# The first down stage of a two-layer block takes the form of the second: eight of eleven blocks of a tile pair by seven products

## The edit

`down0` is built by the code that builds `down1`, with four more pairs of output tiles (`PAIRS * half + j`); it stores its first sums into `fbuf` where `down1` adds to them, and it makes no squares. The token mixing (`tdown0`) is put into `up0`, from its block 5 on, where `up1` begins with block 4; the banks of `up0` are in another order for it. The rotary angles are computed by VectorE in parts after the pairs 1, 2 and 3 of `down0`, in other banks and buffers, and finished after its last pair, with ScalarE's sines behind the stage's own work. GpSimd and the loads follow the same order. In both up stages the splits of mixed tokens now stand between the steps of the convolution. The diff, cut to its core:

```diff
         def down_unit(g):
-            return U0["down1"] + 3 * g
+            return U0[f"down{g // PAIRS}"] + 3 * (g % PAIRS)
+
+        def down_pair(u):
+            return next(((g, u - down_unit(g)) for g in range(2 * PAIRS) if 0 <= u - down_unit(g) < 3), (None, 0))
...
-        DOWN = range(KD // 2)
+        PAIRS = KD // 2
+        DOWN = range(PAIRS)
+
+        def up_bank(half, i):
+            return (0, 2, 4, 6, 0, 2)[i] if half == 0 and i < 6 else 6 if i % 2 else 4
...
         def later_angle(n):
-            return ps[4 + n][:, :]
+            return ps[6 + n][:, :]
 
         def later_turns(n):
-            return fx[:, 9 + n, :]
+            return fx[:, 1 + n, :]
 
...
-        ORDER = ["start", "lat", "attn", "tmix", "mix", "wo", "res1", "up0", "rope", "down0", "tdown", "up1", "down1", "res2",
+        ORDER = ["start", "lat", "attn", "tmix", "mix", "wo", "res1", "tdown0", "up0", "rope", "down0", "tdown1", "up1", "down1", "res2",
...
+            load_rounds(U0["up0"] // RAW + 1, U0["down0"] // RAW, 1)
+            load_around("down0", "up1")
+            load_rounds(-(-U0["up1"] // RAW), U0["down1"] // RAW, 1)
+            load_around("down1", "res2")
...
+            def split_down(name, before, after):
+                split_rounds((before, U0[name] // RAW))
+                for u in range(U0[name] // RAW * RAW, U0[name]):
+                    pool.wait_ge(landed[u % RAW], 16 * (u // RAW + 1 - missing(u)))
+                    split(u, u % RAW, True)
+                for j in DOWN:
+                    g = j + (PAIRS if name == "down1" else 0)
+                    down_quarter_low(g, 0).then_inc(down_raw, 1)
+                    down_quarter_low(g, 3).then_inc(down_raw, 1)
+                    u = down_unit(g) + 2
+                    hi, lo = [w[:, u % SLOTS].rearrange("p k n -> p (k n)")[:, 0:6 * P] for w in (w_hi, w_lo)]
+                    pool.wait_ge(landed[u % RAW], 16 * (u // RAW + 1 - missing(u)))
+                    pool.wait_ge(tail_in, 16 * (g + 1))
+                    pool.wait_ge(*down_product(g, 1))
+                    pool.sem_inc(pool_held, 1)
+                    pool.tensor_scalar(hi, raw[:, u % RAW, 0:6 * P], 1.0, 0.0, ALU.mult, ALU.add).then_inc(hi_ready, 3)
+                    pool.wait_ge(hi_ready, u + 1)
+                    pool.tensor_tensor(lo, raw[:, u % RAW, 0:6 * P], hi.bitcast(F32), ALU.subtract).then_inc(down_tail_part, 1)
+                    down_quarter_low(g, 6).then_inc(split_ready, 3)
+                first = U0[after]
+                for u in range(first, -(-first // RAW) * RAW):
+                    pool.wait_ge(landed[u % RAW], 16 * (u // RAW + 1 - missing(u)))
+                    if u == first:
+                        pool.wait_ge(*down_product(g, 5))
+                    split(u, u % RAW, u > first)
+
+            split_down("down0", after, "up1")
+            split_down("down1", -(-U0["up1"] // RAW), "res2")
...
+                    down_d, rope_d, rope_a = S["down0"]["dve"], S["rope"]["dve"], S["rope"]["act"]
                     for n in range(2):
+                        if n:
+                            pe.wait_ge(down_d.sem, down_d.at(f"f{KD - 1}"))
                         unit(u + n, (u + n) % 2, 4 + n)
+                    pe.wait_ge(rope_a.sem, rope_a.at("abs1"))
...
-                if half == 0:
-                    with pe.Fori(0, 2) as i:
-                        for m2 in range(2):
-                            if m2:
-                                for m in (2, 3):
-                                    pe.wait_ge(a.sem, a.at(f"f{m}", i - 1))
-                            for v in range(3):
-                                c = 3 * m2 + v
-                                pe.wait_ge(split_ready, i * 6 + (U0[name] + c + 1))
-                                for kb in range(8):
-                                    n = 8 * v + kb
-                                    if n >= 2 * HJ:
-                                        break
-                                    m, k = n // HJ, n % HJ
-                                    if m2 == 0 and n == HJ - 1:
-                                        pe.wait_ge(up_d.sem, up_d.at("lo", HJ - 1))
-                                    s = (U0[name] + c) % 2
-                                    mm = split_mm(ps[2 * m2 + m][:, :], w_hi[:, s, kb], w_lo[:, s, kb],
-                                                  f_hi[:, k], f_lo[:, k], k == 0, k == HJ - 1)
-                                mm.then_inc(unit_done, 1)
-                        for m in (0, 1):
-                            pe.wait_ge(a.sem, a.at(f"f{m}", i))
...
+                def down_seven(g, t, out, start=False, stop=False):
+
+                    hi, lo = down_slot(g, t)
+                    if t == 6:
+                        pe.wait_ge(split_ready, down_unit(g) + 3)
+                    elif t in (0, 3):
+                        pe.wait_ge(down_raw, 2 * g + t // 3 + 1)
+                    else:
+                        pe.wait_ge(down_low, 4 * g + {1: 1, 2: 2, 4: 3, 5: 4}[t])
+                    for k in range(4):
+                        x_hi, x_lo = down_tokens(t, k)
+                        mm = split_mm(out, hi[:, k], lo[:, k], x_hi, x_lo, start and k == 0, stop and k == 3, True)
+                    if t < SEVEN - 1:
+                        mm.then_inc(down_done, 1)
+                    else:
+                        mm.then_inc(unit_done, 2)
+
+                def down_rest(g, out, first, start):
+
+                    for k in range(3):
+                        if g == PAIRS * half and first == 0 and k == 2:
+                            pe.wait_ge(up_d.sem, up_d.at("lo", HJ - 1))
+                        s = (g + 1) % 2
+                        mm = split_mm(out, w_hi[:, s, first + k], w_lo[:, s, first + k], f_hi[:, 8 + k], f_lo[:, 8 + k],
+                                      start and k == 0, k == 2, not start)
+                    return mm
+
+                tokens_d = S[f"tdown{half}"]["dve"]
+                pe.wait_ge(tokens_d.sem, tokens_d.total)
+                for j in DOWN:
+                    g = PAIRS * half + j
+                    both, early, late = down_both[:, EARLY_HALF], down_apart[:, EARLY_HALF], down_apart[:, LATE_HALF]
+                    if j:
+                        pe.wait_ge(d.sem, d.at(f"e{2 * j - 1}"))
+                    down_seven(g, 0, both, start=True)
+                    if j:
+                        pe.wait_ge(d.sem, d.at(f"f{2 * j - 2}"))
+                    down_seven(g, 1, late, start=True)
+                    pe.wait_ge(a.sem, a.at(f"k1{j}"))
+                    down_seven(g, 2, both)
+                    down_seven(g, 3, early)
+                    pe.wait_ge(a.sem, a.at(f"k2{j}"))
+                    down_seven(g, 4, both)
+                    pe.wait_ge(a.sem, a.at(f"k5{j}"))
+                    down_seven(g, 5, late)
+                    pe.wait_ge(down_tail_part, g + 1)
+                    down_rest(g, down_apart[:, :], 0, False).then_inc(down_first, 1)
+                    pe.wait_ge(d.sem, d.at(f"u{j}"))
+                    down_seven(g, 6, both, stop=True)
+                    if j:
+                        pe.wait_ge(d.sem, d.at(f"f{2 * j - 1}"))
+                    down_rest(g, down_tail[:, :], 3, True).then_inc(unit_done, 1)
...
-                    for i in range(2):
-                        for m in range(4):
-                            act.wait_ge(unit_done, i * 6 + (U0[name] + 3 * (m // 2) + 2 + m % 2))
-                            a.done(act.activation(fbuf[:, 4 * i + m], ps[m][:, :], ACT.Copy), f"f{m}")
-                            if i == 0 and m == 2:
-                                ra, rd = S["rope"]["act"], S["rope"]["dve"]
-                                act.wait_ge(rd.sem, rd.at("clip1"))
-                                for n in range(2):
-                                    ra.done(act.activation(rope_sin[:, 1 + n, :], later_angle(n), ACT.Sin), f"sin{n}")
-                                for n in range(2):
-                                    ra.done(act.activation(later_turns(n), later_angle(n), ACT.Abs), f"abs{n}")
-                            elif i == 0 and m == 3:
-                                act.wait_ge(rd.sem, rd.at("quarter1"))
-                                for n in range(2):
-                                    ra.done(act.activation(rope_cos[:, 1 + n, :], later_turns(n), ACT.Sin), f"cos{n}")
-                            elif i and m == 0:
-                                split_p(ra, 2)
...
+                    ra, rd, rz = enter(act, "act", "rope", (), "up0")
+                    act.wait_ge(rd.sem, rd.at("clip1"))
+                    for n in range(2):
+                        ra.done(act.activation(rope_sin[:, 1 + n, :], later_angle(n), ACT.Sin), f"sin{n}")
+                    for n in range(2):
+                        ra.done(act.activation(later_turns(n), later_angle(n), ACT.Abs), f"abs{n}")
```

(226 more changed lines are left out.)

452 lines of the change are left out of this document (109 added, 343 removed).

## The program it belongs to

```python
def _rmsnorm(x, g):
    xf = x.astype(jnp.float32)
    y = xf * lax.rsqrt(jnp.mean(xf * xf, axis=-1, keepdims=True) + EPS)
    return (y * g.astype(jnp.float32)).astype(x.dtype)

def _causal_dwconv3(x, w):
    s = x.shape[1]
    xp = jnp.pad(x, ((0, 0), (CONV_WIDTH - 1, 0), (0, 0)))
    return xp[:, 0:s] * w[0] + xp[:, 1:s + 1] * w[1] + xp[:, 2:s + 2] * w[2]
...
def first_block(...):
...
        u2 = _rmsnorm(h, g_ffn_pre[i])
        up = _causal_dwconv3(u2 @ w_ffn_up[i], conv_ffn_w[i]) + b_ffn_conv[i]
        f_gate, f_val = up[..., :D_FF], up[..., D_FF:]
        f = (jax.nn.gelu(f_gate, approximate=True) * f_val) @ w_ffn_down[i]
        h = h + _rmsnorm(f, g_ffn_post[i])
...
def rope_tables(positions, rot_dim):
    inv_freq = ROPE_THETA_2 ** (-jnp.arange(0, rot_dim, 2, dtype=jnp.float32) / rot_dim)
    ang = positions.astype(jnp.float32)[..., None] * inv_freq
    return jnp.cos(ang), jnp.sin(ang)
```

## The kernel as it stood

| | before |
|---|---|
| median of 3 runs | 1671.62 us |
| the profiled execution: its time, its span | 1671.49 us, 1669.7 us |
| TensorE matrix products: busy, number | 1662.3 us (100%), 8130 |
| VectorE busy | 1031.9 us (62%) |
| ScalarE busy | 678.8 us (41%) |
| GpSimd busy | 939.2 us (56%) |
| chain that ended last: TensorE, VectorE | 98%, 1% |
| granted TensorE clock, mean | 0.999 of full speed |

### Profiler output for the unedited kernel

How to read it: one execution, slowest core, us unless ns; L and a number is a source line. 1 busy time by engine, 2 the same in 40 slices (tenths; PEclk the granted TensorE clock), 3 DMA queues, 4 the chain that set the end, 5 groups by cost and what they waited for, 6 DMA issues and landing times.

```text
span 1669.7 us, 22669 instructions
## 1 busy us (share of the span) xinstructions
PE 1662.3 (100%) x8130; PEld 1400.8 (84%) x8130; DVE 1031.9 (62%) x1808; ACT 678.8 (41%) x1308; POOL 939.2 (56%) x587
## 2 busy tenths in 40 slices
PE   9999999999999999999999999999999999999998
PEld 7888899888888889987888888888888888888887
DVE  7876766266642577656668444448667967775244
ACT  5556643253222244345633332323523147765022
POOL 7555545656666665466746565546664663333654
PEclk9999999999999999999999999999999999999999
DMA  6322233323233222423322222222232221111322
GB/s 213 88 63 89 65 113 116 99 89 101 94 108 101 91 98 84 131 89 101 101 76 89 76 89 88 76 82 97 93 109 76 90 97 50 45 51 61 91 98 76
DMA packets 58498, 152.23 MB, mean 91 GB/s; under 512 B 17057, under 2 KB 18721, under 8 KB 58401
## 3 DMA queue, kind: packets, MB, share of 16 engines
q1 hardware_dynamic: 57392, 149.10, 27.7%
q10 hardware_dynamic: 1008, 1.84, 0.3%
HBM read 148.82 MB, written 2.10 MB: 90 GB/s over the span
## 4 chain that ended last, share of the span: by engine, by line
PE 98%; DVE 1%; DMA 0%; ACT 0%; issue 0%; SPq 0%; DVEq 0%; POOLq 0%; POOL 0%
PE bank L1192 29%; PE bank L1194 29%; PE bank L1193 29%; PE bank L2164 1%; PE bank L2007 1%; PE bank L2004 1%; PE bank L2003 1%; PE bank L1722 1%; PE bank L1723 1%; PE bank L1726 1%; PE bank L1387 1%; PE bank L1212 0%; PE bank L1586 0%; PE bank L1583 0%; PE bank L1582 0%; PE bank L1226 0%
## 5 line engine op out<-in xcount | busy, mean ns | idle before, releaser
L1047 POOL TENSOR_TENSOR w_lo<-raw,w_hi 128x1024 fp32r<-128x1024 f32 (+1 forms) x245 | 569.9, 2326 | 20.4
L1045 POOL TENSOR_SCALAR w_hi<-raw 128x1024 fp32r<-128x1024 f32 (+1 forms) x245 | 255.1, 1041 | 572.2 <-issue 437.0
L1192 PE MATMUL bank<-op_hi,w_hi 128*128 128x512 f32 (+1 forms) x916 | 355.0, 388 | 0.5 <-DVE op_lo L3224 0.4
L1194 PE MATMUL bank<-op_hi,w_lo 128*128 128x512 f32 (+1 forms) x916 | 351.8, 384 | 0.0
L1193 PE MATMUL bank<-op_lo,w_hi 128*128 128x512 f32 (+1 forms) x916 | 351.6, 384 | 0.0
L1192 PE MATMUL bank<-r,w_hi 128*128 128x512 f32 (+1 forms) x856 | 332.7, 389 | 0.1
L1194 PE MATMUL bank<-r,w_lo 128*128 128x512 f32 (+1 forms) x856 | 327.3, 382 | 0.0
L1193 PE MATMUL bank<-r,w_hi 128*128 128x512 f32 (+1 forms) x840 | 322.7, 384 | 0.0
L1192 PEld LDWEIGHTS bank<-op_hi,w_hi 128*128 128x128 f32 x916 | 172.4, 188 | 34.3 <-POOL w_lo L1047 0.8
L1194 PEld LDWEIGHTS bank<-op_hi,w_lo 128*128 128x128 f32 x916 | 172.1, 188 | 34.5
L1193 PEld LDWEIGHTS bank<-op_lo,w_hi 128*128 128x128 f32 x916 | 172.3, 188 | 32.2
(11 more groups left out here) (419 smaller groups left out, 2733.2 us busy)
## 6 DMA issues: line engine op xcount, KB each, us to landing
raw<-in_weights SPq DMA_DIRECT2D x259, 512.0 KB, 3.4
raw<-in_weights SPq DMA_DIRECT2D x12, 192.0 KB, 2.9
out<-h SPq DMA_DIRECT2D x8, 256.0 KB, 2.0
h<-in_x SPq DMA_DIRECT2D x3, 512.0 KB, 7.8
raw<-in_weights SPq DMA_DIRECT2D x4, 320.0 KB, 2.9
raw<-in_weights SPq DMA_DIRECT2D x8, 128.0 KB, 2.6
raw<-in_weights SPq DMA_DIRECT2D x6, 160.0 KB, 2.6
cst<-in_consts SPq DMA_DIRECT2D x1, 832.0 KB, 10.7
```

The costliest lines, as they stand in the source:

```text
L1045: pool.tensor_scalar(hi, raw[:, r, at:w], 1.0, 0.0, ALU.mult, ALU.add).then_inc(hi_ready, 1)
L1047: pool.tensor_tensor(lo, raw[:, r, at:w], hi.bitcast(F32), ALU.subtract).then_inc(split_ready, 1)
L1192: pe.matmul(o, ah, bh, start=start, stop=False, skip_group_check=skip)
L1194: return pe.matmul(o, al, bh, start=False, stop=stop, skip_group_check=skip)
```

## A guess before measuring

TensorE was taken to bound the kernel where the change acts; the first down stage was to save 3.2 to 3.6 us with the up stages unchanged, so 1671.6 - 3.5 = 1668.1 us, range 1666.6 to 1670.2 us.

## On the chip

The kernel needs nearly the same time, 0.16% more.

| | before | after |
|---|---|---|
| median | 1670.22 us (20 runs) | 1673.22 us (20 runs) |
| all runs | 1669.92 to 1671.9 us | 1671.23 to 1674.07 us |
| the profiled execution: its time, its span | 1671.49 us, 1669.7 us | 1674.07 us, 1672.3 us |
| ratio, 95% interval | | 1.0016 [1.0009, 1.0023] |

The change makes the kernel slower by 0.16%, some 3 us, where 3.5 us less were forecast. The forecast started from 1671.62 us, the median of three runs; twenty runs of the same kernel have a median of 1670.22 us, so the saving that it expected would have ended near 1666.7 us. The profiled execution after the change is the slowest of its twenty: eight took 1673.78 to 1674.07 us at a mean granted clock of 0.998, eleven 1672.85 to 1673.27 us at 0.999, and one 1671.23 us at 1.000.

What follows compares the result with a forecast made beforehand.

Steps and rivals of the forecast that it cites:

- The arithmetic of TensorE: First down stage: 9% fewer columns in the second stage's form, TensorE wholly busy, 60.27 - 56.67 = 3.6 us saved.
- TensorE's one wait for GpSimd's split: Old first down stage: one wait on a late weight split, 0.1 us idle and a first product of 0.50 us.
- the better of the forecast's two cases: New first down stage: no split late, 3.6 us saved; with one late split, 3.2 us.
- The base: Time of the whole kernel before the change, 1671.6 us, from which the forecast subtracted 3.5 us.
- The step that failed: Up stages: token mixing on VectorE left TensorE without a gap in the second, so both were expected to keep their length.
- The forecast's worst case: First down stage: 1.5 us of delay in each of three pairs makes 1672.5 us, slower by 0.9; slower given 0.07.
- The rival named: Rotary angles delay the sum before TensorE's seventh product, or second up stage's first splits come late; slower given 0.07.
- The rotary angles between the pairs: First down stage: angles put into three pairs delay a sum TensorE needs, 1.5 us each; slower given 0.07.
- The late splits of the second up stage: Start of the second up stage: its first splits come late, no separate size; slower given 0.07.

## Afterwards

### Why the prediction was wrong

**The arithmetic of TensorE was right.** The forecast put the new first down stage at the 56.67 us of the second, 3.2 to 3.6 us less than before, and the kernel at 1668.1 us; it took 1673.22 us. With the token mixing left out the stage took 56.80 us and the kernel 1667.03 us against 1670.3; with the mixing kept and ScalarE's copies moved off the chain it took 56.98 us and 1668.18 us. TensorE's one wait for GpSimd's split in the old stage is gone too, as in the better of the forecast's two cases. The saving exists. The base was 1.4 us too high, since two of its three runs (1671.62 and 1671.78 us) were among the slower ones of this kernel; that moves the end of the forecast and not its sign.

**The step that failed: "The second up stage carries the same token mixing on VectorE, and it left TensorE without a gap ... I expect the up stages to keep their length."** The up stages did keep their length for TensorE, the second to the hundredth and the first within 0.4 us (119.57 against 119.20 from its first product to its end); what was passed over is how late ScalarE and VectorE end them. The two up stages look alike to TensorE, but VectorE enters them differently. It starts the second one at once, 5.6 us after TensorE, having waited 20 us for it:

```profile
529.90 0.70 DVE L3218 TENSOR_TENSOR bank<-bank,fx 128x512 f32<-128x512 f32 x1 [20.24 <-PE bank L1194]
```

In the first it is busy with the norm of the residual when TensorE is already at the blocks. The profile puts the wait of the next line down to TensorE, but the scaling begins as ScalarE's copy of the norm ends (370.99 + 0.60):

```profile
371.67 0.70 DVE L3218 TENSOR_TENSOR bank<-bank,fx 128x512 f32<-128x512 f32 x1 [1.60 <-PE bank L1194]
...
379.84 0.69 DVE L3218 TENSOR_TENSOR bank<-bank,fx 128x512 f32<-128x512 f32 x1
```

(371.67 is the scaling of the first block's first bank, 379.84 that of the second block's.)

TensorE's stage ends at 463.99 and is 119.68 us of work, so 371.67 is about 27 us into it, some 22 us later than in the second stage (an estimate: part of that work is done ahead of the norm). VectorE then catches up at 8.07 us a block (8.17 for the first) against TensorE's 10.88, and gets level only at about 431 us; the 8.1 us for which it waits on TensorE from there to the end are the whole room of the first up stage, and 5.7 us of them stand ahead of the last block.

The change puts more than that into the chain. Eight copies by ScalarE each lengthen a block from 8.07 to 8.55 us: 3.9 us in all. Four mixings each lengthen a block by 1.6 us more: 6.4 us (the splits of the mixed tokens, put between the steps of the convolution, cost nothing). The sums and low parts of the first pair's weights, ahead of the last block, take from 462.91 to 468.10: 5.2 us, 1.1 of them in one sum that took 1.80 us. Together 15.5 us, against 5.7 us of room ahead of that point: by this the last block's scaling comes 9.8 us later, and in the traces it moved by 9.4, from 458.75 to 468.10. As a result the last block's scaling begins 3.6 us after the down stage (468.10 against 464.49), where in the second down stage it begins 1.4 us before it (642.50 against 643.94). In that one, too, ScalarE's copy of the first product comes just in time, ending at 646.51 for a third product at 646.81:

```profile
646.14 0.37 ACT L2679 ACTIVATE fx<-bank 128x256 f32<-128x256 f32 x1
```

So even the stage taken as the model had 0.3 us to spare, and 5 us of lateness came out as waits: TensorE stood still for 0.83 and 3.55 us. The second wait was for that one copy, but the copy alone is not the cause: made some five microseconds earlier, it left TensorE to wait 3.42 us for a later operand, and the kernel took 1673.57 us.

**The clock was not in the sum.** The forecast's worst case was 1.5 us of waiting in each of three pairs, paid once. One wait of 3.55 us cost more than itself: TensorE came back at 1.2 GHz for 5.7 us, which is another 2.4 us. Of the 7.4 us lost in the profiled execution, a third is this. That execution is the slowest of twenty, and a mean granted clock of 0.999 in eleven others and of 1.000 in one (1671.23 us), against its 0.998, suggests that these paid less for the clock; no trace of them shows it.

**The rival named was the wrong one.** The rotary angles between the pairs did nothing: TensorE is idle nowhere in the stage but at its start, and the two kernels that lost that wait (the one without the mixing, the one with the copies moved) kept the angles. The late splits of the second up stage did not come either; that stage is 119.68 us in every trace, although the last of the rotary work makes VectorE begin its first block 10.6 us after TensorE (539.16 against 528.60), where it was 5.6 before.

**The main cause of the measured outcome** is therefore the lateness of the ScalarE and VectorE chain at the end of the first up stage: with the mixing taken out of that stage, and the down stage unchanged, the kernel went from 1673.22 to 1667.03 us, and with eight copies of 0.5 us moved off the chain to 1668.18 us.

### What to carry to other kernels

That a form runs without a gap in one stage says nothing of a twin stage until it is known how late the helping engines enter it: read for each engine when its first instruction of the stage starts, and what it waits for towards the end. Waits on the bottleneck engine are the room (8.1 us here), and added work in a chain that alternates between two engines counts in full, copies of half a microsecond too. If the room is passed, price the wait with the slow clock behind it, not by its length alone; and where the whole chain is late, moving the one instruction that is waited for only shows the next late one.

### What the runs showed of the hardware

The clock fell during a single wait. In the 3.55 us after the change in which TensorE had nothing to do the granted clock averages 0.85, and it is at 0.50 when work returns, for 5.7 us. After the wait of 3.42 us in the kernel with the first sum copied early, the work came back at full clock (products 0.12 us apart) for about one microsecond and only then went to 0.21, as its chain of waits shows:

```profile
474.72 0.36 PE bank L1214
...
475.67 0.12 PE bank L1214
...
475.92 0.21 PE bank L1216
```

That stage is 1.2 us shorter than the one after the change. The two traces are not of like executions, though, the fastest of ten here and the slowest of twenty there, and the times of each kernel lie in groups, 1.5 and 0.9 us apart. So this can be a difference between executions and not between the two kernels; that was not shown either way.

The clock also dips with no idle time. In the trace of before, behind the second norm of the residual, where TensorE has just run products of one column (busy 2.80 of 2.80 us up to 752.8, and on):

```profile
750.00:752.80 2.80, 2.80 (x18) 2.45 (x18) 0.33 (x1) 0.73 (x3) 0.30 (x1) 1.00 0.45 174
752.80:757.00 4.20, 4.20 (x21) 3.47 (x22) 1.28 (x5) 2.37 (x4) 2.75 (x4) 0.77 0.04 13
757.00:761.00 4.00, 4.00 (x17) 3.08 (x16) 3.29 (x5) 1.33 (x3) 1.10 (x2) 0.81 0.48 128
```

That is 1.7 us in all by the two averages. The trace of after has a clock of 1.00 there, although it too is of an upper group of its kernel. The times of the kernel before lie in two groups, most of them 1669.9 to 1670.6 us and fewer 1671.4 to 1672.0, as far apart as this dip is long, and the kernel with the copies behind the split has two groups 1.6 us apart. That the dip makes the groups was not shown; it was seen in two profiled executions of an upper group (before, and the copies behind the split), and not in two of a lower one (the mixing left out, and the first sum copied early). After the change the slow stretch behind TensorE's wait can make groups as well. A difference of 0.1% between single executions of this program says nothing on a change.
